# Adding unread TensorE transposes to the waits around the merge stage of a hybrid encoder step

**Profiler page.** One profiled execution on the slowest core, in us unless ns is written; L12 is line 12 of the kernel. 1 busy time (PEld: TensorE's weight loads), 2 busy tenths in 40 slices (PEclk: granted clock), 3 DMA queues, 4 the chain that ended last, 5 costly groups with the idle time before them and its releaser, 6 DMA issues.

```text
span 1702.8 us, 23126 instructions
## 1 busy us (share of the span) xinstructions
PE 1594.1 (94%) x8247; PEld 1301.9 (76%) x8247; DVE 1039.8 (61%) x1247; ACT 764.9 (45%) x812; POOL 564.6 (33%) x452
## 2 busy tenths in 40 slices
PE   7999999999999999997999994799999999999993
PEld 6888787778878778885788883577878777777772
DVE  5211355565655425444655556688888888888885
ACT  4210342232333322213421212577777777777773
POOL 2310354352553404321001102233443444444334
PEclk9999999999999999997999997799999999999996
DMA  6222432332230414326433352799999999999986
GB/s 222 100 93 70 127 118 70 114 108 66 64 119 32 129 45 136 130 91 245 176 136 111 123 196 89 284 355 364 360 373 369 365 373 366 371 375 367 370 297 235
DMA packets 111809, 346.40 MB, mean 203 GB/s; under 512 B 15996, under 2 KB 44844, under 8 KB 86016
## 3 DMA queue, kind: packets, MB, share of 16 engines
q1 hardware_dynamic: 101312, 327.08, 52.1%
q0 software_dynamic: 10432, 18.45, 4.2%
HBM read 301.90 MB, written 65.34 MB: 216 GB/s over the span
## 4 chain that ended last, share of the span: by engine, by line
PE 25%; DMA 13%; POOL 5%; DVE 4%; issue 4%; ACT 2%; POOLq 0%; SPq 0%; ACTq 0%; DVEq 0%
DMA x_nat<-h_mid,gather_at 7%; DMA we_raw<-in_w_experts 5%; DVE we_lo L1954 2%; PE banks_ffn L1792 2%; PE banks_ffn L1284 2%; PE banks_ffn L1794 2%; PE banks_ffn L1793 2%; POOL x_mid L2039 2%; PE banks_ffn L1286 2%; PE banks_ffn L1285 2%; PE banks_ffn L1271 2%; PE banks_ffn L1273 2%; PE banks_ffn L1272 2%; POOL scatter_at L2036 1%; PE banks_ffn L1278 1%
## 5 line engine op out<-in xcount | busy, mean ns | idle before, releaser
L1954 DVE TENSOR_TENSOR we_lo<-we_raw,we_hi 128x2048 fp32r<-128x2048 f32 x192 | 432.7, 2287 | 56.4 <-ACT we_hi L1857 53.0
L1857 ACT ACTIVATE we_hi<-we_raw 128x2048 fp32r<-128x2048 f32 x186 | 353.0, 1916 | 88.6 <-PE banks_ffn L1794 71.0
L956 PE MATMUL p_bank<-w_hi,ht_hi 128*128 128x512 f32 x720 | 305.0, 424 | 1.9 <-DVE ht_lo L723 1.6
L958 PE MATMUL p_bank<-w_hi,ht_lo 128*128 128x512 f32 x720 | 284.0, 394 | 0.0
L957 PE MATMUL p_bank<-w_lo,ht_hi 128*128 128x512 f32 x720 | 283.1, 393 | 0.0
L1792 PE MATMUL banks_ffn<-we_hi,x_hi 128*128 128x512 f32 x512 | 207.2, 405 | 2.9 <-DVE x_lo L1958 2.9
L924 POOL TENSOR_TENSOR beta<-beta,prod 128x512 f32<-128x512 f32 (+3 forms) x120 | 131.8, 1111 | 217.4 <-DVE prod L776 217.4
L1794 PE MATMUL banks_ffn<-we_hi,x_lo 128*128 128x512 f32 x512 | 201.6, 394 | 0.0
L1793 PE MATMUL banks_ffn<-we_lo,x_hi 128*128 128x512 f32 x512 | 201.2, 393 | 0.0
L776 DVE TENSOR_TENSOR_SCAN prod<-keep,prod 128x512 f32<-128x512 f32 (+3 forms) x120 | 128.3, 1098 | 83.9 <-ACT keep L631 78.9
L719 DVE COPY stage<-p_bank 128x512 f32<-128x512 f32 x90 | 61.9, 687 | 171.5 <-PE p_bank L958 171.2
(11 more groups left out here) (330 smaller groups left out, 2736.3 us busy)
## 6 DMA issues: line engine op xcount, KB each, us to landing
we_raw<-in_w_experts SPq DMA_DIRECT2D x192, 1024.0 KB, 10.9
projected<-stage SPq DMA_DIRECT2D x90, 256.0 KB, 2.0
w_raw<-in_w_main SPq DMA_DIRECT2D x80, 256.0 KB, 4.6
gates<-projected SPq DMA_DIRECT2D x9, 1024.0 KB, 5.0
qkvr<-projected SPq DMA_DIRECT2D x9, 768.0 KB, 4.5
o_nat<-mixed SPq DMA_DIRECT2D x9, 512.0 KB, 3.3
x_mid<-x_new SPq DMA_DIRECT2D x9, 512.0 KB, 2.9
h_mid<-h_new SPq DMA_DIRECT2D x9, 512.0 KB, 2.6
```

Of the source, the lines that this page charges most:

```text
L956: pe.matmul(out, ht_hi[:, k, rows], w_hi[:, j], start=(k == 0), stop=False)
L958: last = pe.matmul(out, ht_lo[:, k, rows], w_hi[:, j], start=False, stop=(k == KD - 1))
L1857: act.activation(w_hi[:, j], w_raw[:, j], ACT.Copy).then_inc(high[j], 1)
L1954: dve.tensor_tensor(w_lo[:, j], w_raw[:, j], w_hi[:, j].bitcast(F32), ALU.subtract).then_inc(split[j], 1)
```

**Old kernel.**

| what | value |
| --- | --- |
| time, median of 3 runs | 1704.96 us (1703.61 to 1706.57) |
| time of the profiled execution | 1704.49 us |
| its span | 1702.8 us |
| mean granted TensorE clock | 0.972 |
| TensorE busy | 1594.1 us (94%) |
| VectorE busy | 1039.8 us (61%) |
| ScalarE busy | 764.9 us (45%) |
| GpSimd busy | 564.6 us (33%) |
| TensorE in the chain that ended last | 25% of the span |
| DMA in that chain | 13% of the span |

**Computes.**

```python
y_a = o_a.reshape(B, S, MIX_WIDTH) @ w_branch[0]
y_b = o_b.reshape(B, S, MIX_WIDTH) @ w_branch[1]
gates = jax.nn.sigmoid(g_br.reshape(B, S, N_BRANCH, D_MODEL))
x = x + ((gates[:, :, 0] * y_a + gates[:, :, 1] * y_b) @ w_out).astype(x.dtype)
h2 = rms_norm(x, norm_ffn_gain).reshape(B * S, D_MODEL)
# hier_moe: group and expert logits of h2, top 1 of 4 groups, top 2 of 8 experts in it
# routed_experts, for each block of at most 128 rows of one expert e:
(jax.nn.silu(xblk @ w_gate[e]) * (xblk @ w_up[e])) @ w_down[e]
```

**Modification.**

`keep_awake` issues a number of 128x128 transposes of the identity on TensorE into a stretch of PSUM that nobody reads. It is called at nine places between the last projection product and the second expert: 32 transposes after the last projection product, 24 and 20 around the turning of the first merge tile, 18, 6, 50 and 64 between the routing steps of the last tiles, 30 and 14 around the turning of the first expert's rows. No other engine's instructions change. In `mix_in` one wait is added ahead of the 32 transposes, for the copy that empties the PSUM bank into which they write.

```diff
--- before.py
+++ after.py
@@ -103,6 +103,12 @@
 
 def columns(i, size=P):
     return bass.ds(i * size, size)
+
+
+def keep_awake(pe, s, out, count):
+
+    for _ in range(count):
+        pe.transpose(out, s.ident[:], s.ident[:])
 
 
 def constants_pool(pool, s, iota, tri, made, done):
@@ -1124,6 +1130,8 @@
                                          nat_v[:, v, h * DH:(h + 1) * DH],
                                          start=(a + n == i + 1 and j == 0), stop=(a == 0 and j == n - 1))
                     last.then_inc(attended, 1)
+            pe.wait_ge(evacuated, len(groups) - 1)
+            keep_awake(pe, s, p_bank[:, len(groups) % BANKS, 0:P], 32)
 
 
 def expert_piece(s, io, j, expert):
@@ -1346,9 +1354,13 @@
         if routes:
             count(pe, t - 2)
 
+    unread = y[:, 1, N:N + P]
+
     def tensor(pe):
+        keep_awake(pe, s, unread, 24)
         pe.wait_ge(o_in, 16)
         turned(pe, o_nat).then_inc(o_turned, 1)
+        keep_awake(pe, s, unread, 20)
         step_pe(pe, 0, output=False, routes=False, first=True)
         step_pe(pe, 1, routes=False, second=True)
         pe.wait_ge(small_in, 48)
@@ -1364,12 +1376,16 @@
         output_half(pe, 1).then_inc(out_done, 1)
         pe.wait_ge(m_done, TILES)
         route(pe, SAMPLE - 1, route_late)
+        keep_awake(pe, s, unread, 18)
         turn_h(pe, SAMPLE)
+        keep_awake(pe, s, unread, 6)
         pe.wait_ge(logits_read, SAMPLE)
         route(pe, SAMPLE, route_late)
         pe.wait_ge(counts_read, SAMPLE)
         count(pe, SAMPLE - 1)
+        keep_awake(pe, s, unread, 50)
         count(pe, SAMPLE, counts_of(SAMPLE))
+        keep_awake(pe, s, unread, 64)
 
     def h_evac(act, t):
         act.wait_ge(h_turned_s, t + 1)
@@ -1670,7 +1686,7 @@
     link.x_stored, link.h_stored, link.scattered = x_stored, h_stored, scattered
     link.x_done, link.h_done, link.hot_done, link.b_done, link.out_done, link.squared = (
         x_done, h_done, hot_done, b_done, out_done, squared)
-    link.gain, link.m, link.m_b, link.h_new = gain, m, m_b, h_new
+    link.gain, link.m, link.m_b, link.h_new, link.unread = gain, m, m_b, h_new, unread
     return sync, tensor, scalar, vector, gpsimd
 
 
@@ -1826,7 +1842,9 @@
         pe.wait_ge(table_in, 16)
         for a in range(2):
             pe.transpose(listed[:, a], table[:, :, a], s.ident[0:EXPERTS, 0:EXPERTS]).then_inc(table_turned, 1)
+        keep_awake(pe, s, link.unread, 30)
         turn_rows(pe, 0, first=True)
+        keep_awake(pe, s, link.unread, 14)
         gate_up(pe, 0, x_second)
         turn_hidden(pe, 0)
         gate_up(pe, 1)
```

**Forecast.** The prediction took TensorE to bound the merge loop and the weight stream to set the pace after the first expert's products. Gains of 2.9, 1.1 and 1.5 us made 5.5 us: 1699.5 us, range 1696.3 to 1703.2.

**Effect.** Run time stayed within half a per cent, down by 0.26%.

The changed kernel took 1702.81 us as a median (1698.51 to 1704.84), the kernel before 1705.56 us beside it; the ratio is 0.9974, with a 95% interval from 0.9966 to 0.9981. That is 2.75 us faster, half of the 5.5 us that were forecast, and inside the stated range near its upper end. The profiled execution took 1701.38 us, with a span of 1699.7 us against 1702.8 us before and a mean granted clock of 0.987 against 0.972.

What follows compares the result with a forecast made beforehand.

Steps and rivals of the forecast that it cites:

- the 2.9 us of the first branch: First branch: 15 products at full clock save 15 x 0.19 = 2.9 us on the chain, handed on by the merge loop.
- The products of the first branch run at half the clock before: First branch, 793.6 to 800 us: 15 products at clock 0.51, about 0.42 us each; expected at full clock, starting at 793.7.
- Turning the last tile at full clock: Turning the last tile behind the merge loop: from 1.98 to about 0.9 us, a gain of 1.1 us.
- its faster routing: Routing of the last tile: gives nothing, as ScalarE's 3.60 us of weight rounding runs beside it.
- The first expert gives 1.5 us of 2.7: First expert's products at 0.53 of the clock: 14 x 0.19 = 2.7 us, 1.5 counted, as the weight stream then sets the pace.
- the 4 us of the forecast: Start of the first expert's weight stream: 4 us earlier, by the first branch and the turning of the last tile.
- The strongest way to the other side: Fillers at low clock delay work: 2.5 us before last count, 1.5 first rows, 1 barrier; no clock gain, 1710 us.

**Why the direction was right and the size half of the forecast.**

The measured gain, 2.75 us (ratio 0.9974, interval 0.9966 to 0.9981), comes from TensorE running at its full clock behind the last output product, and not from the first branch (the products of merge tile 0 with the branch weights). With the fillers, the unread transposes, of that later part alone the kernel was faster by 0.32% (ratio 0.9968, interval 0.9956 to 0.9980), with those around the first branch alone it was as fast as before (1.0, interval 0.9991 to 1.0009). The largest part is the first expert: with only the 30 and 14 transposes around the turning of its rows the kernel was 3.1 us faster (ratio 0.9979, interval 0.9970 to 0.9988), as much as with all nine groups within the noise. In the profiled execution of the changed kernel the lead over the kernel before is 0.17 us at the routing behind the last output product, 1.07 us at the first expert's first product, with the last tile turned faster in between, and 3.51 us when the first half of that expert's products is done. The total came nearer to the forecast than its terms, which is partly luck: the 2.9 us of the first branch were missing, and the first expert gave about 0.9 us more than was counted.

Point by point:

- *The products of the first branch run at half the clock before, and fillers bring them to the full one.* Right: the granted clock of that stretch went from 0.51 to 1.00, and the branch was done 3.1 us earlier, 0.3 us of it because it began earlier.
- *The 2.9 us that the first branch saves lie on the chain, and the merge loop hands them on.* This step failed. The forecast held the branch against the splitting of its weights alone. But its result is multiplied by the gates, whose sigmoid ScalarE works out only after it has rounded the last branch weight and the gates have landed behind the weights: until 804.4 us in the changed kernel. VectorE's second product with the gates had waited 1.52 us for TensorE before; now it waited for nothing but the operation ahead of it, and the merged tile, the gated sum of the two branches, could be turned 2.2 us earlier and not 3.1. TensorE's wait for that tile grew from 2.92 to 3.90 us. In that longer wait the clock fell, and the second tile's first products ran at half of it: from the turning of the merged tile to that of the third tile's attention rows it took 18.89 us, against 17.28 us before. So 1.6 us of 2.2 went back; another 0.4 us went in small steps along the merge loop, at full clock and for a reason that no run shows, and at the routing behind the last output product 0.17 us were left. With 24 more transposes in that wait the stretch took 17.26 us, and from the start of the first branch to that routing the merge took 2.9 us less than in the kernel before. Of these, 1.6 us are the clock in that wait, and about 1 us is that the merged tile could be turned earlier in that execution. With the gates as late as in the changed kernel, where that tile was turned 15.97 us after the start of the branch for 17.87 before, only 1.9 us of the 2.9 could have passed on even with the clock held.
- *Turning the last tile at full clock gives 1.1 us, and its faster routing nothing.* Right, and a little high in size: 1.97 us became 1.09 us, and the lead grew by 0.87 us up to the routing of that tile and no further up to the slot table, though the routing itself took 1.95 us for 3.60.
- *The first expert gives 1.5 us of 2.7, as the weight stream sets the pace behind it.* Right that the clock there gives time, low in size: 2.44 us in the changed kernel, 2.7 us with the fillers around that expert alone, counted from the routing behind the last output product. The forecast let the weight stream take back 1.2 us. Up to the second expert's first product it took nothing (the lead was still 3.51 us, 1088.96 for 1092.47), and 3.1 us were left at the end of the span. The DMA share rose from 0.80 to 0.99 in the stretch from 1080 to 1087 us and from 0.72 to 0.91 in that from 1093 to 1098 us, so the start of the stream did have holes that earlier products could fill. The stream itself began 1.1 us earlier (first weights asked for at 1071.30 for 1072.38 us), and not by the 4 us of the forecast, of which 2.9 us were the first branch's.
- *The strongest way to the other side: fillers that find the clock low take twice as long and stand in front of real work.* It came in part. The 30 before the first expert's rows took 5.88 us at a fallen clock; measured from the routing behind the last output product, the rows were turned 0.9 us later than in the kernel without the fillers at the first branch, where the same 30 took 3.49 us. But there was a gain at the clock: the rows were turned in 1.04 us for 1.97, which made up for it. The other groups ended before the work behind them was due.

TensorE's clock also falls, or comes up, at different points in different executions, and that bears on the size. The Trainium skill ("TensorE: Matmul & The Clock Gate", Part 1) says that the point at which the clock comes up varies between runs of one and the same kernel. The traces agree: with the same instructions up to there, the first branch took 13.91 us in the kernel before and 12.40 us in the kernel that had fillers only around the first expert, at a granted clock of 0.51 and 0.70 from 793.6 to 800 us. The fall varies too: behind the first branch the 2.92 us wait for the merged tile left the clock at 1.00 in the kernel before, while a wait of 2.93 us in that other kernel was followed by eight transposes at 1.71 us for 1.06. The second expert block, directly ahead of which no kernel had fillers, ran its first half in 7.19 us in the kernel before and in the changed kernel, and in 5.6 us in two of the others. That is 1.6 us which one profile may show and another not; whether the extra transposes elsewhere have a part in it was not tried. The times of the changed kernel agree with this: the four executions with a mean granted clock of 0.989 had spans of 1696.8 to 1699.0 us, the four with 0.985 spans of 1701.4 to 1703.1 us.

**What to carry to other kernels.**

Unread products in a wait pay where TensorE's next products set the time and have no other input that comes later; ask, before counting the gain, what the consumer of those products waits for besides them. An earlier end can make the next wait longer, and if that wait is not filled as well the clock can fall there and take the gain back, as it did here in waits of 3.8 and 3.9 us. Fillers ahead of data that arrives must be few enough to be done in time at half the clock. Try the groups one at a time: here two of nine gave as much as all of them, within the noise.

**What the hardware showed that was not expected.**

The clock can fall while TensorE is busy with fillers. In the changed kernel the 50 transposes before the last count took 7.33 us, in the kernel without the fillers at the first branch 5.65 us, though they began within 0.05 us of the count before them in both. The stretch in the changed kernel:

```profile
1045.00:1050.00 5.00, 5.00 (x33) 5.00 (x32) 4.06 (x24) 3.89 (x6) 1.28 (x2) 0.66 0.01 3
```

TensorE is busy for 5.00 of 5.00 us, at a granted clock of 0.66 as a mean of both levels; from 1044 to 1045 us it was still 1.00. Ahead of it lay short waits (1.02, 0.55 and 0.88 us) between small pieces of work. The same waits (1.02, 0.55 and 0.89 us) lay there in the kernel whose 50 transposes took 5.65 us, so they alone do not decide it; what does stays open.
